# Output projections with three early steps of their second tile, and the order of five small pieces of work around them

**Profile.** How to read it: one execution, slowest core, us unless ns; L and a number is a source line. 1 busy time by engine, 2 the same in 40 slices (tenths; PEclk the granted TensorE clock), 3 DMA queues, 4 the chain that set the end, 5 groups by cost and what they waited for, 6 DMA issues and landing times. The chain is left out here.

```text
span 2130.5 us, 29579 instructions
## 1 busy us (share of the span) xinstructions
PE 2033.2 (95%) x11736; PEld 1616.3 (76%) x11736; DVE 1077.9 (51%) x1813; ACT 801.8 (38%) x1303; POOL 133.7 (6%) x173
## 2 busy tenths in 40 slices
PE   8999879989999998999999989999999999999997
PEld 6678647858887877888888767886666778888886
DVE  5566375464445535477775244228555554423433
ACT  5432352243323424344443222326555534412421
POOL 0000136600000000000000000000000000000000
PEclk9999989989999999999999989999999999999998
DMA  4133200013222430233333422222111132222332
GB/s 174 65 114 119 89 14 9 3 58 113 93 95 90 131 127 21 89 99 97 91 98 111 165 88 89 90 90 66 35 40 40 60 99 89 97 93 97 99 99 79
DMA packets 48594, 181.96 MB, mean 85 GB/s; under 512 B 5504, under 2 KB 5888, under 8 KB 47840
## 3 DMA queue, kind: packets, MB, share of 16 engines
q1 hardware_dynamic: 44240, 165.61, 23.9%
q0 software_dynamic: 3088, 12.90, 1.8%
q10 hardware_dynamic: 1152, 1.89, 0.3%
HBM read 175.08 MB, written 5.29 MB: 85 GB/s over the span
## 5 line engine op out<-in xcount | busy, mean ns | idle before, releaser
L209 DVE TENSOR_TENSOR weights_lo<-weights_raw,weights_hi 128x1024 fp32r<-128x1024 f32 (+2 forms) x288 | 363.5, 1262 | 813.2 <-ACT weights_hi L201 813.0
L201 ACT ACTIVATE weights_hi<-weights_raw 128x1024 fp32r<-128x1024 f32 (+2 forms) x288 | 313.4, 1088 | 857.2 <-PE sp_ps L234 257.0
L232 PE MATMUL sp_ps<-arena_parts,weights_hi 128*128 128x512 f32 x720 | 283.3, 394 | 3.0 <-DVE arena_parts L293 2.5
L234 PE MATMUL sp_ps<-arena_parts,weights_lo 128*128 128x512 f32 x720 | 280.9, 390 | 0.0
L233 PE MATMUL sp_ps<-arena_parts,weights_hi 128*128 128x512 f32 x720 | 280.9, 390 | 0.0
L232 PE MATMUL end_ps<-arena_parts,weights_hi 128*128 128x512 f32 x576 | 224.8, 390 | 2.2 <-DVE arena_parts L3124 1.7
L234 PE MATMUL end_ps<-arena_parts,weights_lo 128*128 128x512 f32 x576 | 224.1, 389 | 0.0
L233 PE MATMUL end_ps<-arena_parts,weights_hi 128*128 128x512 f32 x576 | 224.1, 389 | 0.0
L232 PE MATMUL fr_ps<-arena_parts,weights_hi 128*128 128x512 f32 (+1 forms) x480 | 182.7, 381 | 6.7 <-DVE arena_parts L293 2.4
L233 PE MATMUL fr_ps<-arena_parts,weights_hi 128*128 128x512 f32 (+1 forms) x480 | 181.1, 377 | 0.0
L234 PE MATMUL fr_ps<-arena_parts,weights_lo 128*128 128x512 f32 (+1 forms) x480 | 181.0, 377 | 0.0
(11 more groups left out here) (388 smaller groups left out, 3047.6 us busy)
## 6 DMA issues: line engine op xcount, KB each, us to landing
weights_raw<-w_up SPq DMA_DIRECT2D x44, 512.0 KB, 3.4
weights_raw<-w_proj SPq DMA_DIRECT2D x38, 512.0 KB, 3.5
weights_raw<-w_gates SPq DMA_DIRECT2D x32, 576.0 KB, 3.7
weights_raw<-w_ca SPq DMA_DIRECT2D x32, 512.0 KB, 3.4
weights_raw<-w_down SPq DMA_DIRECT2D x16, 704.0 KB, 4.2
weights_raw<-w_in SPq DMA_DIRECT2D x22, 512.0 KB, 3.4
weights_raw<-w_logits SPq DMA_DIRECT2D x16, 512.0 KB, 3.5
weights_raw<-w_ff1a SPq DMA_DIRECT2D x16, 512.0 KB, 3.5
```

What stands on the lines that cost most here:

```text
L201: act.activation(self.w_hi[:, g % 2, 0:cols], self.raw[:, g % 2, 0:cols], ACT.Copy).then_inc(self.hi_ready, 1)
L209: dve.tensor_tensor(self.w_lo[:, g % 2, 0:cols], self.raw[:, g % 2, 0:cols], self.w_hi[:, g % 2, 0:cols].bitcast(F32), ALU.subtract).then_ ...
L232: pe.matmul(out, left[0], right[0], start=start, stop=False)
L234: return pe.matmul(out, left[1], right[0], start=False, stop=stop)
```

**Old kernel.**

- median of three runs: 2133.32 us (2125.81 to 2134.75)
- profiled execution: 2132.3 us, span 2130.5 us
- TensorE busy: 2033.2 us (95%), mean granted clock 0.978
- VectorE busy: 1077.9 us (51%)
- ScalarE busy: 801.8 us (38%)
- four evictions of L2704 on ScalarE: median 469 ns each, starts 1435.6 to 1436.7 us
- wait of TensorE at the start of the next stage (L2933): 3.2 us

**Reference program.**

```python
y_rwkv = (group_norm(out) * lnx_w + lnx_b + bonus) * g
branches = einsum("bsnc,ncd->bsnd", stack([y_conv, y_sb, y_rwkv]), branch_proj)
merged = einsum("bsnd,bsnd->bsd", gates, branches)
h = x + merged @ w_mix_out                      # "mix"
k, v = split(rms_norm(mem) @ wkv); q = rms_norm(h) @ wq
h = h + attention(q, k, v) @ wo                 # "cawo"
...
z = rms_norm_2(h) @ w_in                        # "in2"
h = h + merged_2 @ w_out                        # "out2"
```

**Patch.**

`pe_gemm` with a `lowered` semaphore and more than one group now does seven steps of the first group, steps 0 to 2 of the second group, the last step of the first group, and the rest of the second. In the gates, VectorE finishes the fourth tile of the time mix before it splits weight group 3. The memory's splits and squares move from in front of the mix projection into it (behind its tiles 2, 4 and 5). In the cross projections VectorE takes tile n-1 in front of the split of weights n+2 for n over 4. Two of four evictions at the end of the middle region go from ScalarE to VectorE.

```diff
 def pe_gemm(core, pe, n, kc, rhs, ps, width=T, lowered=None):
@@
-        for k in range(kc):
-            pe.wait_ge(lowered, k + 1)
-            mm = product(pe, ps[:, e % 4, 0:width], core.weights(g, k * P, (k + 1) * P), rhs(k), k == 0, k == kc - 1)
-        mm.then_inc(core.groups_done, 1)
-        core.used += 1
-        core.evacs += 1
-        n -= 1
+        early = 3 if n > 1 else 0
+        order = [(0, k) for k in range(kc - 1)] + [(1, k) for k in range(early)] + [(0, kc - 1)] + \
+            [(1, k) for k in range(early, kc if early else 0)]
+        for j, k in order:
+            if j == 0:
+                pe.wait_ge(lowered, k + 1)
+            elif k == 0:
+                core.wait_weights(pe, g + 1)
+                pe.wait_ge(core.banks_free, e + 2)
+            mm = product(pe, ps[:, (e + j) % 4, 0:width], core.weights(g + j, k * P, (k + 1) * P), rhs(k), k == 0, k == kc - 1)
+            if k == kc - 1:
+                mm.then_inc(core.groups_done, 1)
...
 class Gates, vector:
             to.finish(dve, c)
             self.y_split.lo(dve, NW + c)
+            if c == 3:
+                core.split_lo(dve, g0 + 3)
             if c:
                 self.r_split.lo(dve, c - 1)
-            if c == 2:
-                core.split_lo(dve, g0 + 3)
...
 class CrossProjections, vector:
+            if n > 4:
+                take(n - 1)
             core.split_lo(dve, g0 + n + 2)
...
             if n == 4:
                 dve.wait_ge(q_token.ready, 1)
-            if n >= 4:
-                take(n - 1)
+                take(3)
...
 front_region:
                 gates.scalar(act)
-                cross.scalar_memory(act)
-                mix.scalar(act)
+                mix.scalar(act, {2: cross.scalar_splits, 4: cross.scalar_squares})
...
                 gates.vector(dve)
-                cross.vector_memory(dve)
-                mix.vector(dve)
+                mix.vector(dve, {2: cross.vector_splits, 5: cross.vector_sums})
...
 middle_region, scalar:
-                for i in range(NT):
+                for i in range(2):
                     act.activation(group_value[:, i, :], ps[:, i, 0:256], ACT.Copy, scale=both.inverse[:, i:i + 1])
 middle_region, vector:
                 for n in range(22):
+                    if n == 21:
+                        dve.wait_ge(core.groups_done, g0 + 22)
+                        for i in range(2, NT):
+                            dve.tensor_scalar(group_value[:, i, :], ps[:, i, 0:256], both.inverse[:, i:i + 1], None, ALU.mult)
                     core.split_lo(dve, g0 + n + 2)
```

More of the change, by code:

```diff
@@ L255, in pe_gemm @@
         pe.wait_ge(core.banks_free, e + 1)
-        for k in range(kc):
-            pe.wait_ge(lowered, k + 1)
-            mm = product(pe, ps[:, e % 4, 0:width], core.weights(g, k * P, (k + 1) * P), rhs(k), k == 0, k == kc - 1)
-        mm.then_inc(core.groups_done, 1)
-        core.used += 1
-        core.evacs += 1
-        n -= 1
+        early = 3 if n > 1 else 0
[10 more added lines that the diff above has]
+                mm.then_inc(core.groups_done, 1)
+        core.used += 2 if early else 1
+        core.evacs += 2 if early else 1
+        n -= 2 if early else 1
+        if not n:
+            return
     g0, e0 = core.used, core.evacs
@@ L1456, in tensor, with scalar @@
         deep(2)
-    def scalar(self, act):
+    def scalar(self, act, between={}):
         core, squares, gained = self.core, self.squares, self.gained
@@ L1483, in scalar, with vector @@
                 square(n // self.per_tile - 1)
+            if n in between:
+                between[n](act)
         if squares:
             square(KD - 1)
-    def vector(self, dve):
+    def vector(self, dve, between={}):
         core, squares, gained = self.core, self.squares, self.gained
@@ L1518, in vector @@
                     self.beside.vector(dve)
+            if n in between:
+                between[n](dve)
         if self.following:
@@ L1838, in tensor, with scalar_splits @@
         pe_gemm(core, pe, 8, KD, lambda k: core.pair(XN_HI, XN_LO, k), ps)
-    def scalar_memory(self, act):
-        a = self.core.arena
+    def scalar_splits(self, act):
         act.wait_ge(self.mem_in, 16)
@@ L1845, in scalar_memory, with scalar_squares @@
             self.m_split.hi(act, k)
+    def scalar_squares(self, act):
+        a = self.core.arena
         for n in range(2):
@@ L1869, in scalar, with vector_splits @@
                     act.activation(self.values[:, m, :], self.ps_v[:, m, :], ACT.Copy, scale=m_token.inverse[:, m // 2:m // 2 + 1])
-    def vector_memory(self, dve):
-        s = self.m_squares
+    def vector_splits(self, dve):
         dve.wait_ge(self.mem_in, 16)
@@ L1875, in vector_memory, with vector_sums @@
             self.m_split.lo(dve, k)
+    def vector_sums(self, dve):
+        s = self.m_squares
         dve.wait_ge(self.m_squared, 2)
```

**After the run.** New time over old: 0.9959, so close to no change.

The changed kernel takes 2121.88 us (median of 12 runs, 2117.61 to 2128.09), the kernel before in the same comparison 2132.64 us (12 runs, 2125.81 to 2135.49). The ratio is 0.9959, with a 95% interval of 0.9945 to 0.9973: 8.7 us faster, 5.8 to 11.7. The ratio is that of the means (2122.66 and 2131.31 us); the medians lie 10.8 us apart. The twelve times of each kernel fall in two groups, 2125.8 to 2127.6 and 2130.2 to 2135.5 us before, 2117.6 to 2119.9 (granted clock 0.981 to 0.982) and 2123.9 to 2128.1 us (0.975 to 0.980) after, and from group to group the change is 7.7 and 7.4 us. The profiled execution spans 2117.4 us.

What follows compares the result with a forecast made beforehand. TensorE was taken to bound the kernel, so the change could only fill waits: 1.9 + 1.7 + 1.0 + 2.4 + 0.3 + 0.7 - 0.4 = 7.6 us, from 2133.3 to 2125.7 us, range 2117 to 2131.

Steps and rivals of the forecast that it cites:

- the wait for the last merged tile: In mix, before the first group's last step: three early steps fill TensorE's wait, 1.9 us won.
- the third group's weights: In mix: the 1.04 us wait for weights goes once memory splits and squares are moved inside, 1.0 us won.
- Gates: TensorE's wait for the time mix's fourth tile goes as the weight split comes later, 2.4 us won.
- Out2: Second output projection: the wait for the last merged tile before the first group's last step goes, 1.7 us won.
- End of the middle region: Two of four 0.47 us evictions leave ScalarE there, 0.7 us won.
- the inside of these projections: Cross projections: an eviction ahead of each weight split makes splits later; weight waits may grow by 0.4 us.
- In2: Projection in2: an allowance of 0.3 us won.
- cawo's 2.5 us wait: In cawo: a single wait before the first step, not the last, so it stays at 2.5 us.
- its strongest danger: Mix, cawo, in2, out2: first groups end 2 us later; late third-group splits could outweigh the gain, giving 2137 us.

**Why the prediction was right, and where its steps were wrong.**

The forecast was 2125.7 us, 7.6 us won, in a range of 2117 to 2131; measured were 2121.88 us and, by the ratio, 8.7 us won (5.8 to 11.7). The stretches that the change touches became 7.1 us shorter in the trace. The rest of the 8.7 us is not shown to come from the change: the executions of one kernel spread over 10 us with the granted clock.

**The main cause: in two places TensorE no longer waits for an input.** In mix (the first output projection) the stretch from the gates' last logits eviction to the third residual addition fell from 19.89 to 16.48 us, 3.41 us won. In the gates the stretch up to the fourth logits eviction fell from 59.86 to 57.21 us, 2.65 us won. That is 6.1 of the 7.1 us. With the gates' reordering alone the gates' stretch took 56.91 us, and the change without the early steps kept 57.17 us there: this part stands by itself.

**Mix: the sum was right, the way to it was not seen.** The prediction added up 1.9 us for the wait for the last merged tile and 1.0 us for the third group's weights, as if each went by its own means: the first by three steps of the second group put in front of the first group's last step (the early steps), the second by moving the memory's squares and sums. They do not add up so. With the early steps alone mix took 19.89 us, exactly as before: TensorE reached the third group some 2 us earlier and waited 3.1 us in place of 1.04, since ScalarE and VectorE were still at the memory's squares. With the memory's work moved alone it took 18.54 us, with both 16.48. A wait that is filled is worth something only up to the next thing that is ready at a fixed time. With all of the change but the memory's work back in front, mix took 21.54 us: the early steps were there and won nothing, and behind a 3.1 us wait the granted clock was 0.57 for 4 us, which fits the 1.65 us above 19.89. The change moves both, so the total held, at 3.4 us in place of 2.9.

**Gates: right.** 2.4 us forecast for taking a weight split and its wait out of the way of the fourth tile, 2.65 us measured. The difference lies within what the clock does to this stretch: the four kernels without the reordering took 59.86 to 60.54 us.

**Out2 (the second output projection): mis-sized, as most of it was given back.** 1.7 us was forecast for its early steps. The wait went, and the stretch became 1.95 us shorter, but the stretch behind it became 1.35 us longer: where 16 small matmuls sum the squares, the granted clock fell to 1.2 GHz in every trace with the early steps (three of three) and in no trace without them (none of five). Net 0.6 us. What in the earlier start brings the low clock was not isolated. With only the evictions moved, and no early steps, the whole last region took 448.6 us too, against 449.3 before, so differences of this size also come from where the other half-clock stretches fall, and a net gain in this region is not shown.

**End of the middle region: wrong.** 0.7 us was forecast for taking two of ScalarE's four evictions away; 3.5 us stayed 3.5 us, in the changed kernel and with the two moves of evictions alone. The evictions ended at 1437.19 us. VectorE's weight split ended at 1436.99, and SyncE, which issues the next weight load behind it, was busy until 1437.35: this path was the later one already, the evictions' move left it where it was, and the next stage's first matmul came 0.44 us after it before and after the change. The prediction looked at ScalarE's tail of work and not at this one.

**End of the cross projections: missed.** One eviction in place of two now stands behind the last weight split, and the way from the last matmul to the next stage went from 4.3 to 3.7 us (3.7 also with the two eviction moves alone). The prediction did not look at this end. It priced the inside of these projections, at 0.4 us lost by later weight splits; with the rest of mix they became 0.16 us longer, but not by that: TensorE's waits for weights fell there from 1.9 to 1.4 us. With the two moves of evictions alone the inside became 0.5 us shorter (119.7 us against 120.2), so this move gains where a loss was forecast. In the changed kernel the early steps take it back: 119.4 us without them, 120.3 with them. ScalarE's weight splits wait for weight loads in that stretch in both traces; that this is what takes back the time was not tested.

**In2 and cawo.** 0.3 us allowed for in2 did not come (589.1 us both times); cawo's 2.5 us wait stands before the first step and stayed, as forecast. The prediction named as its strongest danger that each first group ends 2 us later and the splits behind it come late, at 2137 us, a time for which it gave no sum. In the middle region (cawo to in2) that cost at most 0.2 us: 588.9 us without the early steps, 589.1 with them. Behind mix the early steps gave back 0.8 of 2.1 us, as said above, and behind out2 1.35 of 1.95 us by the clock.

The wrong terms, 0.7 + 0.3 + 1.1 us too much and 0.6 + 0.2 + 0.5 + 0.3 us too little (cross end, cross inside, mix, gates), nearly cancel. The total was closer than its parts, and that is luck.

The Trainium skill, in "Perfetto Trace Analysis", section "Optimization Strategy" under "Identifying Performance Opportunities", advises to find the gaps on the busiest engine, to see which semaphore ends each, and to make that dependency start sooner. The trace agrees for the gates (2.65 us from one such gap), and for mix only in part: filling the 1.9 us gap alone gave 0, and with the memory's work moved as well the two gaps gave 3.41 us.

**What to carry to other kernels.**

When steps of a later group are put into a wait, look up when the group after that gets its weights: if the engines that split them are busy with something else until a fixed time, the wait only moves (1.9 + 1.0 us became 0 + 3.1). Move that other work first, then fill the wait. At the end of a stage list the last instruction of every engine, SyncE's load issues too: here the next stage followed the latest of them. For gains of 1 to 3 us in 2130, cut the traces at common events; with ten runs each, none of the four single parts could be told from no change by time (ratios 0.9987 to 1.0).

**What was not expected of the hardware.**

- The two profiled executions of before and after differ by 6.1 us in stages without a difference in the code. The first stage lacks a stretch of low clock near 96 us in one of them (41 matmuls in 11 us against 28), and the second has a granted clock of 0.78 against 0.85.
- The same 3.1 us wait of TensorE in mix was followed by a half-clock stretch in one trace (0.57 over the next 4 us, and mix 1.65 us longer) and by none in another, so such a wait may cost 1.65 us beyond its own 3.1.
- With out2 2 us ahead by the early steps, the matmuls around the 16 small ones behind it met the low clock in three of three traces, and in none of the five without; that gave back 1.3 us of a 2 us gain.
